# Output projection by seven block products in place of eight, on merged activations kept in a ring

### Which function is being tuned?

```python
p = einsum('bsd,dc->bsc', x, w_in)                    # ua va za xb cb bb zb ga gb
ya = chunked_sgu(ua, va, ...) * silu(za)
yb = short_gated_conv(xb, cb, bb, ...) * silu(zb)
merged = sigmoid(ga + ..) * (ya @ w_oa) + sigmoid(gb + ..) * (yb @ w_ob)
out = einsum('bsd,de->bse', merged, w_out)            # the stage that changes
x = layer_norm(DN_ALPHA * x + out, ln_g, ln_b)
```

### Which lines change?

The output projection becomes 16 quads `d`, each of two rows of 128 tokens by two times 512 columns, made of two by two blocks with an inner length of 1024, and computed by seven block products of eight matmuls. DVE forms four sums of blocks of `merged` for each tile of the branch projections, and ScalarE's queue stores them beside the plain blocks, so `mg_s` has eight blocks where it had four, of which seven are read. The sums of `w_out` are four per half of the columns, seven on DVE and one on POOL. `merged` now comes in as 28 loads of 512 KB into a ring of eight buffers. The first product of a quad is copied by ScalarE to SBUF (P1). DVE puts the products together: nine additions per quad. PE's fifth, sixth and seventh product each wait for one of them, as they add to a bank in which an earlier product was first read. Two rows are closed together, every second quad from the fifth on; the buffers of `x` are five, and half of the products with `ln_g` move from DVE to POOL.

```diff
-DG = [(c, n) for n in range(4) for c in range(4)]
-DG += [(c, n) for c in range(4, NCH) for n in range(4)]
-NXY = 6
+ND = 16
+NXY = 5
+RING = 8
+def d_tb(d): return d // 4
+def d_cq(d): return d // 2 if d < 4 else d % 2
+def d_pr(d): return d % 2 if d < 4 else d % 4 // 2
+def d_row(d, j): return 4 * d_tb(d) + 2 * d_pr(d) + j
+ROW_AT = [r ^ 1 for r in range(NCH)]
+def close_quad(p): return 2 + p // 2 if p < 4 else 2 * (p // 2) + 1
+def d_places(d): return [p for p in range(NCH) if close_quad(p) == d]
...
+    XY = [view(o, 8192, F32) for o in (R2_O, T_O + 16384, T_O + 24576, R2_O + 24576, R2_O + 16384)]
+    P1 = [view(T_O + 32768 + i * 2048, 2048, F32) for i in range(2)]
...
+        def mg(d, i):
+            n = 7 * d_tb(d) + i
+            if d % 4 == 0:
+                e.wait_ge(s_ml[n % RING], 16 * (n // RING + 1))
+            return MGR[n % RING][:, :, d_pr(d) * 128:(d_pr(d) + 1) * 128]
+        def d_product(out, lhs, rhs, more=False):
+            for k in range(8):
+                m = e.matmul(out, lhs[:, k], rhs[:, k], start=(k == 0 and not more), stop=(k == 7), skip_group_check=more)
+            m.then_inc(s_d, 1)
+        for d in range(ND):
+            wd, first = WD[d_cq(d)], d in (0, 2)
+            sums = s_wd[d_cq(d)]
+            if d >= 2:
+                e.wait_ge(s_res, 9 * (d - 2) + 4)
             else:
-                e.wait_ge(s_res, dg - 7)
-            for k in range(KC):
-                m = e.matmul(ps[:, dg % 8, :], MGS[tb % 2][:, k, (c % 4) * 128:(c % 4 + 1) * 128], WO[n][:, k, :],
-                             start=(k == 0), stop=(k == KC - 1))
-            m.then_inc(s_d, 1)
+                e.wait_ge(s_con, 4 * (158 + d) + 1)
+            if first:
+                e.wait_ge(s_wo[d_cq(d)][0], 16)
+            d_product(b11(d), mg(d, 0), wd[0])
+            if d >= 2:
+                e.wait_ge(s_res, 9 * (d - 2) + 9)
+            else:
+                e.wait_ge(s_con, 4 * (158 + d) + 4)
+            if first:
+                e.wait_ge(sums, 2)
+            d_product(b21(d), mg(d, 1), wd[4])
+            if first:
+                e.wait_ge(sums, 3) if d == 0 else e.wait_ge(s_wp, 1)
+            d_product(b12(d), mg(d, 2), wd[1])
+            e.wait_ge(s_p1, d + 1)
+            if first:
+                e.wait_ge(s_wo[d_cq(d)][3], 16)
+            d_product(b11(d), mg(d, 3), wd[3], more=True)
+            e.wait_ge(s_res, 9 * d + 1)
+            d_product(b21(d), mg(d, 4), wd[5], more=True)
+            e.wait_ge(s_res, 9 * d + 2)
+            if first:
+                e.wait_ge(sums, 4 if d == 0 else 3)
+            d_product(b12(d), mg(d, 5), wd[6], more=True)
+            e.wait_ge(s_res, 9 * d + 6)
+            d_product(b21(d), mg(d, 6), wd[2], more=True)
...
+        def store_sums(u, r):
+            e.wait_ge(s_t, 4 * (2 * u + r) + 4)
+            for t in (1, 0):
+                e.dma_start(out=mg_d[o_half(u) * 2 + t][:, 4:8, o_block(u, r), :],
+                            in_=ms_of(u, r)[:, :, t, :]).then_inc(s_mq[r][t], 16)
...
+        for d in range(ND):
+            e.wait_ge(s_d, 7 * d + 1)
+            if d >= 2:
+                e.wait_ge(s_res, 9 * (d - 2) + 8)
+            else:
+                for t in range(2):
+                    e.wait_ge(s_ms[0][t], 16 * 8)
+            e.activation(out=P1[d % 2], in_=b11(d), func=AF.Copy).then_inc(s_p1, 1)
...
+            for p in d_places(d - 1):
+                deviation(p)
+            for p in d_places(d - 1):
+                e.wait_ge(s_rc, 2 * p + 2)
+                so = st_base(p)
+                e.activation(out=XY[p % NXY], in_=XY[p % NXY], func=AF.Identity, bias=STAT[:, so + 31:so + 32],
+                             scale=STAT[:, so + 30:so + 31]).then_inc(s_nm, 1)
+        for p in (14, 15):
+            deviation(p)
+            so = st_base(p)
+            e.wait_ge(s_rc, 2 * p + 2)
+            for n in range(4):
+                e.activation(out=piece(p, n), in_=piece(p, n), func=AF.Identity, bias=STAT[:, so + 31:so + 32],
+                             scale=STAT[:, so + 30:so + 31]).then_inc(s_lm, 1)
...
+        def mg_sums(u, r):
+            ms, n = ms_of(u, r), 4 * (2 * u + r)
+            def b(c, h): return MGT[r][:, c, :, h * 256:(h + 1) * 256]
+            e.wait_ge(s_mg, n + 4)
+            if (u, r) not in ((0, 0), (7, 1)):
+                for t in range(2):
+                    e.wait_ge(s_mq[1 - r][t], 16 * (u + r))
+            e.tensor_tensor(out=ms[:, 0], in0=b(0, 1), in1=b(0, 0), op=ALU.subtract).then_inc(s_t, 1)
+            e.tensor_tensor(out=ms[:, 2], in0=b(0, 1), in1=b(1, 1), op=ALU.subtract).then_inc(s_t, 1)
+            e.wait_ge(s_t, n + 1)
+            e.tensor_tensor(out=ms[:, 1], in0=b(1, 1), in1=ms[:, 0], op=ALU.subtract).then_inc(s_t, 1)
+            e.wait_ge(s_t, n + 3)
+            e.tensor_tensor(out=ms[:, 3], in0=b(1, 0), in1=ms[:, 1], op=ALU.subtract).then_inc(s_t, 1)
+        def out_sum(cq, k):
+            dst, x, y, op = ((5, 1, 0, ALU.subtract), (4, 5, 2, ALU.add), (1, 1, 2, ALU.add), (6, 3, 4, ALU.subtract))[k]
+            if k == 0:
+                e.wait_ge(s_q, 7 * (158 + 2 * cq))
+            for b in (x, y):
+                if b < 4 and not (k == 2 and b == 1):
+                    e.wait_ge(s_wo[cq][b], 16)
+            if k > 0:
+                e.wait_ge(s_wd[cq], min(k, 2))
+            e.tensor_tensor(out=WDF[cq][dst], in0=WDF[cq][x], in1=WDF[cq][y], op=op).then_inc(s_wd[cq], 1)
...
+                if q >= 158 and k % 2 == 1:
+                    out_sum(0, 2 * (q - 158) + k // 2)
+            if q > 130 and (q - 1) // 2 % 2:
+                mg_sums((q - 129) // 4, (q - 1) % 2)
...
+        for d in range(ND):
+            p0, p1, n = place(d, 0), place(d, 1), 2 * d_cq(d)
+            r = 9 * d
+            row_here(p1)
+            e.wait_ge(s_d, 7 * d + 2)
+            scaled(p1, n, b21(d))
+            for p in d_places(d - 1):
+                scale_shift(p)
+            e.wait_ge(s_d, 7 * d + 3)
+            scaled(p1, n + 1, b12(d))
+            e.wait_ge(s_p1, d + 1)
+            plus(p1, n, P1[d % 2], r + 1)
+            if d == 0:
+                mg_sums(7, 1)
+            row_here(p0)
+            e.wait_ge(s_d, 7 * d + 4)
+            scaled(p0, n, b11(d))
+            plus(p1, n + 1, P1[d % 2], r + 2)
+            stats(p0, n, r + 4)
+            if d == 3:
+                gain(0)
+            e.wait_ge(s_d, 7 * d + 5)
+            plus(p1, n + 1, b21(d), r + 5)
+            if d == 2:
+                out_sum(1, 3)
+            stats(p1, n + 1, r + 6)
+            e.wait_ge(s_d, 7 * d + 6)
+            plus(p1, n, b12(d), r + 3)
+            for p in d_places(d - 1):
+                if p % 2 == 0 and p > 0:
+                    gain(p)
+            scaled(p0, n + 1, P1[d % 2])
+            stats(p1, n, r + 7)
+            if p1 in d_places(d):
+                aggregate(p1, 4 * d + 3)
+            e.wait_ge(s_d, 7 * d + 7)
+            plus(p0, n + 1, b21(d), r + 8)
+            if d == ND - 1:
+                scale_shift(14)
+            stats(p0, n + 1, r + 9)
+            if p0 in d_places(d):
+                aggregate(p0, 4 * d + 4)
+            if d == 0:
+                out_sum(1, 0)
+                out_sum(1, 1)
...
+        last_gain(14, 2)
+        last_gain(14, 3)
+        scale_shift(15)
+        last_bias(14, 2, 1)
+        last_bias(14, 3, 2)
+        last_gain(15, 0)
+        last_gain(15, 1)
+        last_bias(15, 0, 3)
+        last_gain(15, 2)
+        last_bias(15, 1, 4)
+        last_bias(15, 2, 5)
...
+        def load_out(q, b, used):
+            cq = (q - 157) // 2
+            e.wait_ge(s_q, 7 * q + used)
+            e.dma_start(out=WDF[cq][b], in_=wf_s[cq, b]).then_inc(s_wo[cq][b], 16)
...
+            if q in (157, 159):
+                load_out(q, 0, 1)
+                load_out(q, 3, 3)
+                load_out(q, 1, 4)
+            if q == 157:
+                load_out(q, 2, 6)
...
+                    if q == 159 and k == 2:
+                        load_out(q, 2, 6)
...
+        e.wait_ge(s_wd[1], 2)
+        e.tensor_tensor(out=WDF[1][1], in0=WDF[1][1], in1=WDF[1][2], op=ALU.add).then_inc(s_wp, 1)
...
+        def bias(p):
+            e.tensor_tensor(out=XY[p % NXY], in0=XY[p % NXY], in1=LNB, op=ALU.add).then_inc(s_lb, 1)
+        for p in range(0, 14, 2):
+            e.wait_ge(s_lg, p // 2 + 1)
+            bias(p)
+            e.wait_ge(s_nm, p + 2)
+            e.tensor_tensor(out=XY[(p + 1) % NXY], in0=XY[(p + 1) % NXY], in1=LNG, op=ALU.mult).then_inc(s_gp, 1)
+            e.wait_ge(s_gp, p // 2 + 1)
+            bias(p + 1)
...
+        def load_xy(p):
+            if p >= NXY:
+                e.wait_ge(s_out[p % NXY], 16 * (p // NXY))
+            e.dma_start(out=XY[p % NXY], in_=xtok_d[rows(p), :]).then_inc(s_xy[p % NXY], 16)
+        def load_mg(n):
+            tb, i = (n // 7 + 2) % 4, n % 7
+            if n >= RING:
```

(152 more changed lines are left out.)

92 lines of the change are left out of this document (32 added, 60 removed).

### Where does the old version spend its time?

How to read it: one execution, slowest core, us unless ns; L and a number is a source line. 1 busy time by engine, 2 the same in 40 slices (tenths; PEclk the granted TensorE clock), 3 DMA queues, 4 the chain that set the end, 5 groups by cost and what they waited for, 6 DMA issues and landing times.

```text
span 2463.0 us, 37301 instructions; the slowest of 8 cores (2454.1 to 2463.0 us)
## 1 busy us (share of the span) xinstructions
PE 2415.0 (98%) x12804; PEld 1205.7 (49%) x12804; DVE 1508.0 (61%) x2430; ACT 504.5 (20%) x777; POOL 341.9 (14%) x313
## 2 busy tenths in 40 slices
PE   5999999999999999999999999999999999999998
PEld 4999644444444444444444444444444443444443
DVE  2777755555565765766657663434447777774866
ACT  1222233333312222121121222222220000000211
POOL 2111122222100000000000000000002232221432
PEclk9999999999999999999999999999999999999999
DMA  9744545445447465656562335454476589659562
GB/s 160 149 107 103 149 118 134 112 107 126 110 69 124 87 109 101 102 95 110 88 112 48 65 78 149 113 149 113 144 251 227 171 290 302 211 191 322 188 232 93
DMA packets 87734, 351.65 MB, mean 143 GB/s; under 512 B 7296, under 2 KB 40192, under 8 KB 58624
## 3 DMA queue, kind: packets, MB, share of 16 engines
q0 software_dynamic: 19920, 151.01, 32.4%
q1 hardware_dynamic: 58640, 189.35, 22.6%
q10 hardware_dynamic: 8992, 8.92, 1.0%
HBM read 360.79 MB, written 122.68 MB: 196 GB/s over the span
## 4 chain that ended last, share of the span: by engine, by line
PE 94%; DMA 3%; DVE 2%; issue 1%; POOL 0%; DVEq 0%; ACT 0%; SPq 0%; ACTq 0%; POOLq 0%
PE ps L331 75%; PE ps L449 9%; PE ps L348 9%; DMA arena<-xT 1%; DMA arena<-g_s 1%; DVE arena L608 1%; PE ps L362 1%; DMA arena<-w_q 1%; PE ps L369 1%; DVE arena L626 0%; POOL arena L1055 0%; DVE ps L643 0%; DVE arena L717 0%; DVE arena L664 0%; DVE arena L652 0%
## 5 line engine op out<-in xcount | busy, mean ns | idle before, releaser
L331 PE MATMUL ps<-arena 128*128 128x512 bf16 x8960 | 1939.5, 379 | 10.9 <-DVE arena L626 7.2
L331 PEld LDWEIGHTS ps<-arena 128*128 128x128 bf16 x8960 | 874.0, 98 | 1068.0 <-issue 19.9
L608 DVE TENSOR_TENSOR arena<-arena 128x1024 bf16<-128x1024 bf16 x384 | 280.8, 745 | 20.0 <-DMA arena<-wo_s 4.4
L635 DVE TENSOR_TENSOR ps<-arena,ps 128x512 f32<-128x512 f32 x160 | 111.3, 696 | 258.0 <-PE ps L331 257.8
L348 PE MATMUL ps<-arena 128*128 128x256 bf16 x2048 | 230.8, 276 | 27.1 <-DMA arena<-xT 25.7
L348 PEld LDWEIGHTS ps<-arena 128*128 128x128 bf16 x2048 | 201.7, 99 | 53.1 <-issue 28.2
L449 PE MATMUL ps<-arena 128*128 128x512 bf16 x1024 | 221.2, 379 | 0.0
L459 ACT ACTIVATE arena<-ps 128x512 f32<-128x512 f32 x160 | 95.6, 597 | 562.9 <-PE ps L331 561.5
L980 POOL DMA_DIRECT2D arena<-w_q x64 | 34.8, 544 | 1148.7 <-PE ps L331 1110.2
L626 DVE TENSOR_TENSOR arena<-ps,arena 128x512 f32<-128x512 f32 x160 | 110.0, 688 | 129.9 <-PE ps L331 129.7
L630 DVE TENSOR_TENSOR arena<-ps,arena 128x512 f32<-128x512 f32 x160 | 110.1, 688 | 96.2 <-PE ps L331 96.2
(11 more groups left out here) (61 smaller groups left out, 919.3 us busy)
## 6 DMA issues: line engine op xcount, KB each, us to landing
arena<-w_q POOLq DMA_DIRECT2D x64, 1024.0 KB, 11.1
arena<-wo_s POOLq DMA_DIRECT2D x32, 1024.0 KB, 9.4
g_s<-arena SPq DMA_DIRECT2D x29, 1024.0 KB, 4.8
arena<-g_s SPq DMA_DIRECT2D x58, 512.0 KB, 9.7
y_s<-arena SPq DMA_DIRECT2D x32, 768.0 KB, 6.9
arena<-y_s SPq DMA_DIRECT2D x24, 1024.0 KB, 15.8
mx_s<-arena SPq DMA_DIRECT2D x64, 256.0 KB, 3.9
arena<-mx_s SPq DMA_DIRECT2D x16, 1024.0 KB, 7.2
```

The source lines that it names most:

```text
L331: m = e.matmul(out, lhs[:, k], rhs[:, k], start=(k == 0 and not more), stop=(k == 7), skip_group_check=more)
L608: e.tensor_tensor(out=sums[:, k], in0=x, in1=y, op=op).then_inc(s_ws, 1)
L635: e.tensor_tensor(out=b22(q), in0=TB, in1=b21(q), op=ALU.add).then_inc(s_st, 1)
```

### How long did it take before?

| | us |
|---|---|
| median of 3 runs | 2467.79 |
| the profiled execution | 2464.59 |
| its span on the slowest core (core 3) | 2463.0 |
| from the last matmul's end (2453.0) to the end | 10.0 |
| DVE busy in 2180 to 2205, branch projections | 18.76 of 25.00 |
| DVE busy in 2300 to 2350, output projection | 41.60 of 50.00 |
| share of the DMA engines in use, 2230 to 2235, 2235 to 2240, 2240 to 2260 | 1.02, 0.99, 0.99 |
| longest wait of DVE for a row of `x` (up to 2255.33) | 8.40 |
| median time of a load of 2 MB of `merged`, issue to landing, from 2150 on | 15.3 |

### Faster or slower?

Change in run time: +6.8%.

The changed kernel takes 2636.73 us (median of 4 runs, 2621.18 to 2644.51) against 2467.61 us: ratio 1.0677, 95% interval 1.0661 to 1.0692. It is 6.8% slower, about 169 us; the forecast was 2460 us.

The account below looks back on a forecast made before the run. The prediction took PE to bound the output projection: 27.6 us of matmuls saved, less 8 (start), 4 (row buffer), 5 (late blocks) and 3.5 (end), gave 7.1 us, from 2467.8 to about 2460 us, range 2448 to 2471.

Parts of the forecast that it names:

- what the change adds lies mostly beside PE's path: Output projection: PE bounds it, so added work mostly runs beside PE; only four places were expected to delay it.
- The matmuls saved: Output projection: 896 matmuls of the same shape in place of 1024, so 128 fall away, 27.6 us.
- DVE needs 10.9 us of the 12.1 us of a quad and keeps up: Output projection, per quad: DVE's work near 10.9 us fits beside PE's 56 matmuls of 12.1 us, nine tenths full.
- The 0.69 us: Output projection, per quad: DVE's nine additions, and its four statistics, were priced at about 0.69 us each.
- The start of the stage, put at 8 us: Start of the output projection: DMA already in use at 0.99, late rows of x, added sums of w_out and merged: 8 us.
- late rows of `x`: Start of the output projection: rows of x, up to 8.4 us late for DVE before, named within the 8 us.
- Late blocks of `merged` behind row stores, put at 5 us: Quads 8 and 12: blocks queued behind stores of rows 4, 5, 8 and 9 come late, about 5 us together.
- The 4 us for the fifth row's buffer: Quad 4: row place 5 reuses place 0's buffer, freed after POOL's 4.5 us addition; a wait of about 4 us.
- The end, put at 3.5 us more: After the last product: two rows close at once, twice as many pieces follow, 13.5 us in place of 10.
- The strongest way to the other side: Row ring of five and pair closings stall PE in every pair of quads: 19 us more, about 2479 us.
- the chance of 0.17 for slower: Whole kernel: chance of slower 0.17, beside 0.62 for faster by over 0.2% and 0.21 for within 0.2%.

### Why was the prediction wrong?

The kernel came out 6.8% slower, 2636.7 us for 2467.6 us, where 2460 us was forecast and the range ended at 2471 us. The main cause is one buffer for the sums of `merged` in the branch projections: DVE formed a tile's sums one quad, 12.1 us, after the previous tile's and waited for those to be stored, 76.2 us in seven waits, with PE standing behind it. With the sums' stores reading the buffer of the plain blocks and that wait gone (the stored sums are then left out, the number and size of stores and the vector work are as they were), the output projection began 70 us earlier (2248.9 for 2319.0 us, medians over cores) and the kernel took 2557.6 us.

- **That what the change adds lies mostly beside PE's path failed, and it is the step that cost most.** The sum priced only the output projection. The four sums per tile and their stores were put down nowhere, since they belong to the branch projections, which looked as if they had room: DVE was busy 18.76 of 25.00 us there. Room on average says nothing of a wait inside the order of DVE's work. The trace of before had what was needed: stores of `merged` took a median of 10.6 us to land, 16.4 us from 2150 us on, and up to 40.3 us, and the diff let a buffer be written again one quad of 12.1 us later. The 1 KB pieces of before had become pieces of 512 bytes, 34224 packets for 8992 on that queue; with the stores in pieces of 2 KB, and only the later loads of blocks in smaller ones for it, the seven waits fell to 21.5 us and the kernel took 2579.3 us.
- **The matmuls saved were right, 128 of them and 27.6 us at full clock, but the clock was not full.** The granted clock of the stage was 1.00 before, the level of 2.4 GHz, and 0.88 after, a mean of that level and 1.2 GHz: in one wait in the branch projections, in which PE worked for 0.92 us of 15, the clock was 0.63 in the mean, and 0.50 in the 4 us that followed. The sum counted delays and not the slower matmuls that follow them. In the stage PE was busy 212.9 us for 896 matmuls that take 193.5 us at 0.216 us each, 19 us of the 27.6 given back while it was working. Ahead of the stage the same cost 18.6 us, beside 80.9 us more in which PE stood.
- **That DVE needs 10.9 us of the 12.1 us of a quad and keeps up failed.** It was busy 215.5 us in the 16 quads, 13.5 each, as three operations per quad have both inputs in SBUF and took 1.4 to 1.7 us in the mean, up to 7.50 us, while GpSimd held them back. The 0.69 us came from rows whose second input was in PSUM, and for these it held, 0.68 us. With the copy of the first product in PSUM instead of SBUF DVE was busy 174.8 us, 10.9 a quad, and the stage got 22.6 us shorter (257.6 to 235.0 us), the largest loss inside it that a run isolated. The count of DVE's work was right; that GpSimd would hold some of it back was put at nothing.
- **The start of the stage, put at 8 us, was mis-sized.** The first 88 matmuls took from 2331.3 to 2370.1 us, 38.8 us where they take 19.0 at 0.216 us each. PE waited 16.7 us for ScalarE's copy, which stood behind the issue of stores (two took 10.99 us together); with stores in pieces of 2 KB the wait was 6.3 us. Of the causes named, late rows of `x` did not show, DVE waited for none in the stage. The sums had a small part: PE waited 3.2 us for one of `w_out`. The larger part was a queue that holds up the engine that feeds it.
- **Late blocks of `merged` behind row stores, put at 5 us: right in mechanism, too small.** PE waited 14.3 us for them, in quads 8 and 12 as forecast, and moving those loads to another queue shortened the stage by 20 us. The 4 us for the fifth row's buffer did not come as forecast: DVE waited for no row of `x` in the stage.
- **The end, put at 3.5 us more, cost 11.3 us,** 21.7 us after the last matmul begins for 10.4 before. It was right that two rows closing at once make it longer; the pieces of ScalarE, DVE and GpSimd wait in turn for each other, and the 13.5 us for 10 counted them as overlapped. Besides, DVE's ten last pieces, all with both inputs in SBUF, took 1.10 us each in the mean beside GpSimd's six, where the eight of before took 0.74; no run isolated this.
- **The strongest way to the other side** was stalls in every pair of quads, 2479 us. Slower was the outcome, but the way was another, and the chance of 0.17 for slower too small.

The sum as measured on the slowest cores: 99.5 us later into the stage, 58.7 us longer in it, 11.3 us more after it, 169.5 us in all. After three cures (no wait for the sums' stores, block loads on ScalarE's queue, the copy in PSUM) the kernel still took 2511.5 us in the faster of two executions, 44 us over before: the stage began 20 us later, took 235.0 us from first to last matmul where it was 220.8, and the end took 21 us where it was 10.4. Within the stage, on the slowest core, PE was busy 203.8 us at a granted clock of 0.93 and stood 31.9 us, 16.3 of them for ScalarE's copy. What stays open is the 16.5 us ahead of the stage that remained with both the wait and the small pieces gone; the added vector work is the likely cause but no run isolated it. Nor was the end tried, nor a second buffer that really holds the sums, nor all of the edits together.

### What carries over to other kernels?

When a change saves matmuls in one stage by preparing data in another, price the stage that prepares: for every buffer that is written again, compare the time between its uses with the longest landing of its store in the trace, not with the busy share of an engine. Where PE waits for vector operations between products, keep one input of each in PSUM if GpSimd is at work, and count with each stop of PE the slower matmuls after it (18.6 us here for 80.9 us of standing). A queue whose stores are cut into small pieces holds up its engine's own instructions, so nothing urgent should stand behind them.

### What did the runs show of the hardware?

- A DVE operation of 128x512 f32 with both inputs in SBUF took up to 7.50 us while a GpSimd operation ran (median of 32: 0.69 us), 0.68 us with one input in PSUM. GpSimd paid as well, 4.77 us for 4.53 us in the mean. The scalar_tensor_tensor form was held in the same way (1.39 us in the mean).
- The issue of a 256 KB store cut in pieces of 512 bytes held ScalarE for up to 12.58 us in the changed kernel, when others were under way, up to 1.70 us in pieces of 2 KB, and up to 0.44 us in the kernel before, with half as many stores in pieces of 1 KB. The Trainium skill, page "DMA: Bandwidth & Descriptors", section "Queues, rings and completion order", says that each DMA engine takes turns between the queues it has work for, packet by packet. The 76.2 us of waits that became 21.5 us with larger pieces agree with turns in which small pieces move few bytes; no run here shows the turns themselves.
- In a wait in which PE worked for 0.92 us of 15 the granted clock was 0.63 of full speed in the mean and 0.50 in the next 4 us; over the whole output projection with its many short stops it was 0.88, and 1.00 in the kernel before, where PE had no stop.
